# Moving small operations, input splits and PSUM banks in a two-layer encoder kernel

## What was changed

At the start the split of the first piece (KI) moves ahead of the turning of x. The second piece (QI0) is split by column halves, with a signal of its own for the first low half, so that TensorE can use that half alone. The split of the fourth piece moves behind that of the memory. In the cross-attention the steps "over" (which scale the softmax results) come ahead of the value tiles, the four turns TX are made between value pieces, and each output OX waits for its own value tile instead of for all four. Nine tiles get PSUM banks 0 to 3 instead of 6 and 7. In the dense network the wait for banks 6 and 7 moves behind the first block. In the mixture the small operations that followed the second period of the first expert are parted: the places are made before the last period of the first expert, the gates before the last period of the second.

```diff
     ("scores", "X0"), ("scores", "X1"), ("max", "X0"), ("max", "X1"), ("exp", "X0"), ("exp", "X1"),
-    ("tile", "VX0", "a"), ("over", 0), ("tile", "VX1", "a"), ("over", 1),
-    ("tile", "TX0", "a"), ("tile", "TX1", "v"), ("tile", "VX2", "a"), ("tile", "TX2", "a"), ("tile", "TX3", "v"),
-    ("tile", "VX3", "a"),
+    ("over", 0), ("over", 1), ("tile", "VX0", "a"), ("tile", "VX1", "a"),
+    ("tile", "TX2", "a"), ("tile", "TX3", "v"), ("tile", "TX0", "a"), ("tile", "TX1", "v"),
+    ("tile", "VX2", "a"), ("tile", "VX3", "a"),
     ("tile", "OX0", "s"), ("tile", "OX1", "s"), ("tile", "OX2", "s"), ("tile", "OX3", "s"),
...
     ("scores", "X0"), ("scores", "X1"), ("max", "X0"), ("max", "X1"), ("exp", "X0"), ("exp", "X1"),
-    ("tile", "VX2", "a"), ("over", 0), ("tile", "VX3", "a"), ("over", 1),
-    ("tile", "TX0", "a"), ("tile", "TX1", "v"), ("tile", "TX2", "a"), ("tile", "TX3", "v"),
+    ("over", 0), ("over", 1), ("tile", "VX2", "a"),
+    ("tile", "TX2", "a"), ("tile", "TX3", "v"), ("tile", "TX0", "a"), ("tile", "TX1", "v"),
+    ("tile", "VX3", "a"),
     ("tile", "OX0", "s"), ("tile", "OX1", "s"), ("tile", "OX2", "s"), ("tile", "OX3", "s"),
...
         "TC2": 5, "YB1": 5, "TX3": 5, "HX3": 5, "HT3": 5, "HF3": 5}
+UPPER = {"TC0": 0, "TB1": 1, "TB2": 2, "YB0": 3, "HX1": 0}
 BANK = {}
...
         BANK[tile] = 4
+    elif tile[0] in UPPER or tile in (("HT1", 1), ("HF1", 0)):
+        BANK[tile] = UPPER.get(tile[0], 0)
     elif tile[0] in FOUR and tile not in (("HF2", 1), ("HF3", 1)):
...
         first_half = sem("first_half")
+        first_half_lo = sem("first_half_lo")
         s_mem = sem("s_mem")
...
+            def first_queries(g):
+                bank = begin("QI0", 0)
+                WH, WL = by_tiles(cut(SPH, g)), by_tiles(cut(SPL, g))
+                for m in range(2):
+                    if m == 0:
+                        pe.wait_ge(first_half_lo, 1)
+                    else:
+                        pe.wait_ge(lo_done, g + 1)
+                    c = slice(m * P, (m + 1) * P)
+                    for t in range(KT):
+                        last = mm3(bank[:, m * SEQ:(m + 1) * SEQ], WH[:, t, c], WL[:, t, c], XTH[:, t, :], XTL[:, t, :],
+                                   t == 0, t == KT - 1)
+                ready(last)
             def rows_product(dsts, g, XH, XL):
...
                 else:
-                    exp_done.wait(pe, layer, 4 if group[1] == "0" else 6)
+                    exp_done.wait(pe, layer, 4 if name == "TB0" else 6)
                 bank = begin(name, layer)
...
             def values_x(h, layer):
-                if h == 0:
-                    for name in ("TX2", "TX3", "VX2", "VX3"):
-                        taken(name, layer)
+                for name in ("TX0", "TX1", "VX0") if h == 0 else (f"VX{h}",):
+                    taken(name, layer)
                 bank = begin(f"OX{h}", layer)
...
                     project_turned(name, g, YMH, YML, layer)
+                elif (name, layer) == ("QI0", 0):
+                    first_queries(g)
                 elif kind in ("QI", "QA", "KA", "QB", "KB", "QC", "KC", "QX"):
...
                 taken("HF2", 0)
+                g = FIRST_FFN
+                up(g % SLOTS, g + 1, 4, ffn_g, first=True)
                 for bank in (6, 7):
                     taken(*[t for t in TILES[:TILE_NO["KX2", 1]] if BANK[t] == bank][-1])
-                g = FIRST_FFN
-                up(g % SLOTS, g + 1, 4, ffn_g, first=True)
                 up((g + 1) % SLOTS, g + 2, 6, ffn_u)
...
+            split(0)
             def split_halves(g):
                 act.wait_ge(raw_loaded[g % SLOTS], 16 * (g // SLOTS + 1))
-                half = PIECE // 2
-                high(cut(SPH, g)[:, 0:half], cut(RAW, g)[:, 0:half]).then_inc(first_half, 1)
-                high(cut(SPH, g)[:, half:], cut(RAW, g)[:, half:]).then_inc(hi_done, 1)
+                hi, raw = by_tiles(cut(SPH, g)), by_tiles(cut(RAW, g))
+                high(hi[:, :, 0:P], raw[:, :, 0:P]).then_inc(first_half, 1)
+                high(hi[:, :, P:2 * P], raw[:, :, P:2 * P]).then_inc(hi_done, 1)
...
                 last.then_inc(mem_hi, 1)
-                act.wait_ge(columns_done, 3)
...
                 for k in range(KT // 2):
-                    if k == 2:
-                        split(0)
                     act.wait_ge(tile_ready, TILE_NO[f"HT{k}", 0] + 1)
...
             def lambdas():
+                act.wait_ge(columns_done, 3)
                 act.wait_ge(lam_ready, 1)
...
                     piece = (f"{name}{step[2]}", layer) if kind == "acc" else (name, layer + (kind == "ahead"))
-                    taken_first = (kind, name, layer) == ("tile", "QI0", 0)
-                    if taken_first:
+                    if piece == ("QI1", 0):
                         take(name, layer)
-                    if piece in PIECE_NO:
+                    if piece in PIECE_NO and piece != ("QI0", 0):
...
                             split(g)
-                    if kind == "tile" and not taken_first:
+                    if kind == "tile" and piece != ("QI1", 0):
                         if name[:2] in NORM_ROW:
...
                             memory()
+                            split(PIECE_NO["QI0", 0] + SLOTS - 1)
                         elif step[2] == "a":
...
+            split(0)
             def split_halves(g):
-                half = PIECE // 2
+                hi, lo, raw = by_tiles(cut(SPH, g)), by_tiles(cut(SPL, g)), by_tiles(cut(RAW, g))
                 dve.wait_ge(first_half, 1)
-                low(cut(SPL, g)[:, 0:half], cut(RAW, g)[:, 0:half], cut(SPH, g)[:, 0:half])
+                low(lo[:, :, 0:P], raw[:, :, 0:P], hi[:, :, 0:P]).then_inc(first_half_lo, 1)
                 dve.wait_ge(hi_done, g + 1)
-                low(cut(SPL, g)[:, half:], cut(RAW, g)[:, half:], cut(SPH, g)[:, half:]).then_inc(lo_done, 1)
+                low(lo[:, :, P:2 * P], raw[:, :, P:2 * P], hi[:, :, P:2 * P]).then_inc(lo_done, 1)
...
                 for k in range(KT // 2):
-                    if k == 2:
-                        split(0)
                     part_hi.wait(dve, 0, PARTED.index(f"HT{k}") + 1)
...
                 last.then_inc(mem_done, 1)
+                split(PIECE_NO["QI0", 0] + SLOTS - 1)
...
                     piece = (f"{name}{step[2]}", layer) if kind == "acc" else (name, layer + (kind == "ahead"))
-                    if piece in REFILL:
+                    if piece in REFILL and piece != ("QI0", 0):
...
                 o.link(v.tensor_scalar(chosen[:], left2[:, :, EIGHT], 0.5 * GONE, None, ALU.is_le))
-                def gates():
-
-                    dve.wait_ge(exp2_done, 1)
+                def list_places():
                     o.link(v.tensor_scalar(gtmp[:], left1[:, :, EIGHT], 0.5 * GONE, None, ALU.is_le))
...
                     v.tensor_copy(places[:], spot_sums[:]).then_inc(places_done, 1)
+                def gates():
+                    dve.wait_ge(exp2_done, 1)
                     o.link(v.tensor_scalar(gw[:, :, 2:3], gw[:, :, 1:2], 1.0, None, ALU.add))
...
                 def later_rows():
+                    gates()
                     dve.wait_ge(list_in, 16)
...
                     e = p * PAIR
-                    expert(e, e, not first, made=gates if first else None)
+                    expert(e, e, not first, besides=list_places if first else None)
                     expert(e + 1, e + 1, True, not final,
```

## What the kernel has to compute

```python
def _moe(h, router, w1, w3, w2):
    t = h.reshape(-1, d)
    logits = (t @ router).astype(jnp.float32)
    top_val, top_idx = lax.top_k(logits, TOP_K)
    gates = jax.nn.softmax(top_val, axis=-1)
    gate_full = jnp.sum(jax.nn.one_hot(top_idx, N_EXPERTS) * gates[..., None], axis=1)
    for e in range(N_EXPERTS):
        out = out + gate_full[:, e:e + 1] * _swiglu(t, w1[e], w3[e], w2[e])
    return out.reshape(b, s_len, d)

def reference(...):
    h = x
    for l in range(DEPTH):
        mix = _hybrid_mixer(h, w_in[l], ...)
        h = _layer_norm(ALPHA * h + mix, ln1_g[l], ln1_b[l])
        xa = _mem_cross_attention(h, mem, xattn_wq[l], xattn_wk[l], xattn_wv[l], xattn_wo[l])
        h = _layer_norm(ALPHA * h + xa, ln2_g[l], ln2_b[l])
        f = _swiglu(...) if l % 2 == 0 else _moe(...)
        h = _layer_norm(ALPHA * h + f, ln3_g[l], ln3_b[l])
    return h
```

## The kernel as it stood

| what | value |
|---|---|
| time, median of 3 (lowest to highest) | 1687.36 us (1686.0 to 1689.49) |
| the profiled execution's own time | 1687.75 us |
| its span in the profile | 1685.9 us |
| PE (TensorE matmul) busy | 1653.6 us, 98% |
| DVE (VectorE) busy | 1335.3 us, 79% |
| ACT (ScalarE) busy | 1040.8 us, 62% |
| mean granted TensorE clock | 0.994 of full speed |

### Its profile

One profiled execution on the slowest core, in us unless ns is written; L12 is line 12 of the kernel. 1 busy time (PEld: TensorE's weight loads), 2 busy tenths in 40 slices (PEclk: granted clock), 3 DMA queues, 4 the chain that ended last, 5 costly groups with the idle time before them and its releaser, 6 DMA issues.

```text
span 1685.9 us, 23750 instructions
## 1 busy us (share of the span) xinstructions
PE 1653.6 (98%) x9112; PEld 1426.4 (85%) x9112; DVE 1335.3 (79%) x1147; ACT 1040.8 (62%) x925; POOL 83.8 (5%) x98
## 2 busy tenths in 40 slices
PE   8999999999999999999999999999999999999996
PEld 8998988888899899878888888888888888888885
DVE  6866558555688665799898888898888888888987
ACT  5553435454455544477777677777777777777772
POOL 3000000000030000010020000000100000000000
PEclk9999999999999999999999999999999999999998
DMA  8643545656485253499999999999999999999994
GB/s 258 197 150 126 176 150 178 201 177 198 162 254 174 100 175 126 155 377 394 395 367 395 394 389 378 365 387 371 370 388 373 363 394 360 359 373 381 362 376 149
DMA packets 246252, 481.17 MB, mean 285 GB/s; under 512 B 10585, under 2 KB 86491, under 8 KB 246180
## 3 DMA queue, kind: packets, MB, share of 16 engines
q1 hardware_dynamic: 241204, 465.18, 76.9%
q0 software_dynamic: 4976, 14.99, 2.8%
HBM read 473.85 MB, written 7.88 MB: 286 GB/s over the span
## 4 chain that ended last, share of the span: by engine, by line
PE 92%; DVE 4%; DMA 2%; ACT 2%; issue 1%; DVEq 0%; ACTq 0%
PE PS L986 14%; PE PS L987 14%; PE PS L988 14%; PE PS L1491 11%; PE PS L1492 11%; PE PS L1496 11%; PE PS L1393 5%; PE PS L977 3%; PE PS L1395 2%; DMA R3b<-in_moe_w_dram 1%; DVE SPL L2056 1%; PE PS L1310 1%; PE PS L1257 1%; DMA RAW<-in_w_in_dram 1%; PE PS L1298 1%
## 5 line engine op out<-in xcount | busy, mean ns | idle before, releaser
L2056 DVE TENSOR_TENSOR SPL<-RAW,SPH 128x2048 fp32r<-128x2048 f32 (+2 forms) x106 | 233.8, 2210 | 129.1 <-ACT SPH L1712 128.8
L1491 PE MATMUL PS<-SPH,XGH 128*128 128x512 f32 x672 | 267.0, 397 | 1.0 <-issue 1.0
L1492 PE MATMUL PS<-SPL,XGH 128*128 128x512 f32 x672 | 262.2, 390 | 0.0
L1712 ACT ACTIVATE SPH<-RAW 128x2048 fp32r<-128x2048 f32 (+2 forms) x106 | 195.8, 1850 | 81.2 <-PE PS L988 77.8
L1496 PE MATMUL PS<-SPH,XGL 128*128 128x512 f32 x672 | 180.1, 390 | 0.0
L2056 DVE TENSOR_TENSOR SPL<-R1a_flat,SPH 128x2048 fp32r<-128x2048 f32 x56 | 128.2, 2290 | 26.9 <-ACT SPH L1712 26.9
L1496 PEld LDWEIGHTS PS<-SPH,XGL 128*128 128x128 f32 x672 | 126.1, 188 | 26.7
L1491 PEld LDWEIGHTS PS<-SPH,XGH 128*128 128x128 f32 x672 | 126.3, 188 | 25.9 <-issue 1.2
L1492 PEld LDWEIGHTS PS<-SPL,XGH 128*128 128x128 f32 x672 | 126.4, 188 | 24.8
L2056 DVE TENSOR_TENSOR SPL<-R1b_flat,SPH 128x2048 fp32r<-128x2048 f32 x56 | 128.3, 2292 | 20.6 <-ACT SPH L1712 20.5
L2056 DVE TENSOR_TENSOR S2al<-R2a,S2ah 128x2048 fp32r<-128x2048 f32 x55 | 125.7, 2285 | 12.8 <-ACT S2ah L1712 12.5
(11 more groups left out here) (327 smaller groups left out, 3799.5 us busy)
## 6 DMA issues: line engine op xcount, KB each, us to landing
R1a_flat<-in_moe_w_dram SPq DMA_DIRECT2D x56, 1024.0 KB, 7.8
R1b_flat<-in_moe_w_dram SPq DMA_DIRECT2D x56, 1024.0 KB, 7.9
R3a_flat<-in_moe_w_dram SPq DMA_DIRECT2D x56, 1024.0 KB, 7.7
R3b<-in_moe_w_dram SPq DMA_DIRECT2D x56, 1024.0 KB, 8.2
R2a<-in_moe_w_dram SPq DMA_DIRECT2D x56, 1024.0 KB, 8.2
R2b<-in_moe_w_dram SPq DMA_DIRECT2D x56, 1024.0 KB, 8.4
RAW<-in_ffn_w_dram SPq DMA_DIRECT2D x33, 1024.0 KB, 5.3
RAW<-in_w_in_dram SPq DMA_DIRECT2D x28, 1024.0 KB, 5.3
```

The source lines that it names most:

```text
L1491: mm(dst, XGH[:, t, s], WH[:, i, :], start=(t == 0), stop=False)
L1492: mm(dst, XGH[:, t, s], WL[:, i, :], start=False, stop=False)
L1712: return a.activation(dst, src, ACT.Copy)
L2056: return v.tensor_tensor(dst, src, hi, ALU.subtract)
```

## Timing with the edit

Faster: a run takes 0.83% less time than it did.

The changed kernel takes 1674.02 us (median of 4, 1673.48 to 1674.68) against 1686.97 us in the same series: the ratio is 0.9917, with a 95% interval of 0.9906 to 0.9929. That is 12.95 us less, 0.5 us beyond the fast end of the forecast range. The two profiled spans differ by 1685.9 - 1671.8 = 14.1 us.

What follows compares the result with a forecast made beforehand. TensorE was taken as the bound, busy for 98% of the span. Gains of 4.2 + 2.6 + 1.7 + 1.0 + 1.0 = 10.5 us, less 1.5 us held back, gave 9.0 us: 1678.4 us, range 1674.5 to 1683.5 us.

Steps and rivals of the forecast that it cites:

- smaller waits in general: Across the kernel: TensorE's smaller waits, taken together, give 1.0 us, an estimate.
- waits that would reappear: In the copies and transfers: waits come back behind the earlier work, so 1.5 us of the gain is held back.
- TensorE bounds the kernel, so its waits are what can be won: Whole kernel: TensorE is busy for 98% of the span; only its waits and the clock they cost can be won.
- Moving the gate and place operations is worth the wait and the clock behind it: At the first experts: a 2.5 us wait before L986 and 1.7 us of lowered clock go, 4.2 us together.
- The strongest way to end slower: Ends of two experts: moved small operations stall TensorE twice at 4.2 us, other gains shrink to 2 us: about 1690 us.
- Other banks should free about 1.0 us: L977, on VectorE's queue: the 1.4 us wait is a bank still held; other banks free about 1.0 us of it.
- the two terms of 2.0 us: Other banks at L977, about 1.0 us, and smaller waits, 1.0 us.
- The start: Input stage: TensorE waits 3.3 us for low halves of input pieces; the earlier split and half-piece product win 2.6 us.
- The outputs of the cross-attention: OX no longer waits for the last value piece (0.9 us) nor for a turn's copy (0.8 us): 1.7 us.

## Review

### Why the prediction was right in kind and too small

The change makes the kernel 12.95 us faster (0.77%), and the main cause is that five separate groups of TensorE's waits go, with no product added or removed. Put back one at a time in the changed kernel they cost:

| part put back | time, us | more than 1674.02 | forecast for it |
|---|---|---|---|
| old PSUM banks for the moved tiles | 1677.96 | 3.94 | 1.0 |
| gates and places together, behind the second period | 1677.48 | 3.46 | 4.2 |
| old order of the input stage | 1677.24 | 3.22 | 2.6 |
| old order of the cross-attention | 1676.21 | 2.19 | 1.7 |
| bank wait ahead of the dense network's first block | 1675.02 | 1.00 | none of its own |
| sum | | 13.81 | 9.5 |

The forecast had 1.0 us more for smaller waits in general, and took 1.5 us off for waits that would reappear: 9.0 us in all, 1678.4 us. The parts were timed in later series, in which the kernel before took 0.2 to 0.4 us more than in the first one, so each is uncertain by about half a microsecond.

- **TensorE bounds the kernel, so its waits are what can be won: right.** The parts are nearly additive, 13.81 us one by one against 12.95 us at once; set against the kernel before in their own series they add up to 12.3 us. The 1.5 us held back for waits that reappear was too much: product by product the changed kernel gains 14.6 us at the places of the change and loses about 0.5 us in between.
- **Moving the gate and place operations is worth the wait and the clock behind it: right.** Forecast were 2.5 us of wait and 1.7 us of clock. Put back, they brought a wait of 2.35 us and a clock of 0.72 over 6 us. In the profile the products start 2.51 us late behind the wait and 4.17 us late behind the slow stretch; by the median times it is 3.46 us. That this term came out 0.7 us too large and the start 0.6 us too small, so that the two nearly cancel, is luck.
- **But a fear of the same size was misread.** The strongest way to end slower priced the 4.4 us of small operations at the ends of two experts as two more stalls. In the changed kernel no wait of TensorE on the low half of the turned block is left, so neither place stalls it. Where VectorE idles such work costs little: with the ten place operations (2.05 us) alone put back behind the second period the kernel took 1674.11 us, 0.09 us more, because VectorE had been idle 1.65 us there for ScalarE's rounding of the next block. In the profile the 0.40 us by which they outlast this cost 0.33 us.
- **"Other banks should free about 1.0 us" of the 1.4 us on VectorE's queue, and smaller waits 1.0 us: this is the step that failed.** With the old banks alone put back the kernel took 1677.96 us, 3.94 us more. The forecast counted one row, and of that row 0.9 us did go. It left the others (0.7 us for a turn's copy on VectorE, 0.5 us for key copies, 0.3 us and 0.2 us for value copies) to a guess; all of these are turns that waited for a bank. And it took the idle time in the list as the loss. Sixteen transposes with an idle row of 0.25 us took 2.14 us against 1.66 us without it, 0.48 us, and three turns are of this kind. Two more turns, with 0.13 us of idle time each and no row in the list, lost 0.9 us together. The rows account for 2.6 us of the 3.94; the rest is what they hide. With the dense network's wait, the two terms of 2.0 us measured 4.9 us, which is 2.9 of the 4 us that the forecast was short; 1.0 us is the part of the hold-back that was not needed.
- The Trainium skill, TensorE: Matmul & The Clock Gate, section Single matmul latency, has it that a single bf16 product at full clock lasts about 166 ns longer than its columns take to stream. By that a wait hides about 0.17 us, an estimate for another data type than this kernel's; the trace has 0.23 us at the sixteen transposes.
- **The wait of 1.0 us ahead of the dense network was not counted, since its releaser was given as a split that the change does not move.** With only this wait put back at its old place it returned at 1.0 us, now named after ScalarE's copy of the last key tile. A wait for several signals is shown under the one that came last in the records, and the two ends lay 0.2 us apart. In the changed kernel the block starts 1.5 us before that split has ended, so it does not need it.
- **The start: right in the trace, more in the time.** The lead up to the end of the index products is 2.56 us for a forecast of 2.6; the old order of the input splits put back costs 3.22 us, between 1.9 and 3.9 us by execution. Behind the same wait of 2.93 us the clock stayed at 1.00 in one profile and fell to 0.75 and then 0.68 in another.
- **The outputs of the cross-attention: right, a little too small.** Forecast were the two rows that vanish, 1.7 us. With the old order alone put back the kernel took 1676.21 us, 2.19 us more.

### What to carry to other kernels

Where TensorE is the bound, price a wait by the distance between the starts of the products around it, with and without a wait, and not by the idle row: the profile shows the last products before a wait as still running, which hid 0.23 us at three waits here, as much as their rows show, and kept two others out of the list altogether. Read all rows of one kind as one term, and ask of each wait named after a close call which other signal the instruction needs. Small work that must be done somewhere is put where its engine idles for a transfer or another engine; it cost 3.46 us where 4.4 us of it outlasted a pause of 1.65 us, and 0.09 us (0.33 us in the profile) where 2.05 us of it did.

### What the runs showed of the hardware

The clock's fall behind a wait is not a fixed price. A wait of 2.93 us at the start left it at 1.00 in the profile of the kernel before and brought it to 0.75 with the input stage put back. Behind the wait of 2.35 us that the gates bring, the products' starts move from 0.23 us to 0.43 us apart, as at the lower of the two levels (1.2 and 2.4 GHz), for some 3 us, beginning about 1 us after TensorE resumes. The Trainium skill, TensorE: Matmul & The Clock Gate, section What's actually happening, says that the same kernel has a different number of slow products from run to run. The two profiles at the start are of two kernels, so they do not show it by themselves; five executions of the kernel with the input stage put back, with mean granted clocks of 0.993 to 0.995, agree with it.

The list of waits also moves without the end moving. In the changed kernel the routing ahead of the experts shows 1.99 us of wait for the ONE matrices, and with the gates put back 0.24 us:

```profile
699.83 2.94 PE L1485 MATMUL PS<-ONE,HRH 128*128 128x256 f32 x16 [1.99 <-DVE ONE L2612]
```

```profile
699.91 2.31 PE L1485 MATMUL PS<-ONE,HRH 128*128 128x256 f32 x16 [0.24 <-DVE ONE L2613]
```

Both start within 0.1 us of each other. TensorE runs filler products there while VectorE works out the routing; they ended sooner in the first profile, where the clock was 1.00 from 690 to 698 us, than in the second, where it was 0.71. VectorE sets the time in this stretch, so this part of TensorE's wait is no loss.
